# Mixing weights loaded during pooling, a window of two as two products, and tiles placed at multiples of 128 bytes

## The chip, the cores and the metric

The kernel runs on one core of a Trainium2 chip. The metric is the device time of one execution in microseconds (us); lower is better. TensorE's clock has two levels, 1.2 and 2.4 GHz, and the profile shows the granted share of it.

## The reference

Two transformer blocks follow one another on 2048 tokens of width 1024, all in float32. The change lies in the first block's mixer. Its input projection gives two halves of 512 columns: one goes through a state-space scan and a gate, the other, `v`, through pooling in four groups of 128 columns with windows of 2, 4, 8 and 16 tokens. The two halves are normalised, joined and multiplied by `w_out`:

```python
for k, w in enumerate((2, 4, 8, 16)):            # pool_mixer
    ck = cs[:, :, k]                             # cumulative sum of v over tokens
    lower = jnp.pad(ck, ((0, 0), (w, 0), (0, 0)))[:, :L]
    outs.append((ck - lower) / cnt - vf[:, :, k])
p = jnp.einsum('blkc,kcd->blkd', stack(outs), pool_w) * pool_scale
...
mixed = concat([rmsnorm(ys, ssm_norm_g), rmsnorm(yp, pool_norm_g)])
h = h + mixed @ w_out
n2 = rmsnorm(h, norm2_g)
h = h + (silu(n2 @ w_gate) * (n2 @ w_up)) @ w_down     # 1024 -> 2816 -> 1024
```

The second block has a wide projection, chunked band attention, gated linear attention, an output product and a gated addition, with layer norms.

## The kernel before

The kernel is one program of stages that follow each other with a barrier of all engines between them: input projection, state-space scan, pooling with the gate (`gate_and_pool`), mixing (`w_out_stage`), feed-forward, projection with the gated linear attention woven in (`project`), band attention, output block. Within a stage every engine has its own instruction list, written out by hand, and the lists wait for each other by counters: `e.wait_ge(*pooled(k))` holds an engine until event `pooled` was raised k times. An engine works its list strictly in order, so a wait holds everything behind it.

A float32 product is made of three matmuls on rounded parts (`products`, lines 134 to 136): high part by low part, low by high, high by high. Each matmul has a stationary tile of 128x128 (the weights in TensorE's sense, the second argument of the call) and a moving tile of 128x512 (the third). In the trace the moving tile's name stands first, the stationary one's second. Plain float32 matmuls, such as pooling's, are recorded as two.

*Pooling.* `vT` holds `v` with channels on partitions and 16 + 2048 tokens along the free axis. VectorE makes a window's sums by doubling (`window(k)`, line 950: 1 to 4 additions of about 2050 columns) and then p = sums / w - v (line 957). TensorE multiplies p by that group's weights (line 993) in four pieces of 512 tokens. The gate's path runs beside it in the same 16 turns (k, m): transposes of `g_tok` (line 148), ScalarE's copy (925), the gate's product (1002), sigmoid (936), VectorE's product (972). ScalarE also evicts the pooling product (929). In VectorE's list window 0 is made before the loop; the steps of windows 1 to 3 (3, 4 and 5 steps) are dealt out one per turn, but only from the turn in which the window before is being multiplied. TensorE's turn n waits for `pooled(k + 1)` (k = n // 4).

*Mixing.* `w_out` is read in 8 pieces of 128x1024 into a ring of two (`w_st`); ScalarE makes the high part times the norm's gain (line 1109), VectorE the low part (1169); piece k + 2 is fetched when low part k is done. Token tile n of 128 tokens is split likewise (`split_y`), multiplied in 48 matmuls, its sums of squares by a matmul with ones (1229); tile 0's matmuls go piece by piece as the low parts arrive.

*Feed-forward.* 44 steps (two halves of the tokens by 22 slices of the 2816 columns); in each, gate and up take 96 matmuls (moving `n2`, stationary the gate and up weights) and down takes 48 (moving the down weights, stationary `ff`). *Projection.* 112 pieces of 24 matmuls, in 64 of which the moving tile is the weights in a quarter and the stationary one `hT`, and in 48 the other way round.

*Places.* Tiles lie in a partition's bytes one after another, each start rounded up to 32 bytes: from the bottom upwards (the plain ones) or from the top downwards (`side="right"`). The top lies at byte 229344, which is 96 past a multiple of 128; the first tile from the bottom starts at 16512, a multiple of 128. `quarters` (four tiles of 16 KB for loaded and split weights) and `yT`, over which `n2` is laid, hang from the top. A tile's size then decides where the next one starts: `rs2` (64 bytes) stands first at the bottom, `shift` (32 bytes) just below the feed-forward's tiles.

Of the kernel before, what the change touches and what calls it, by code (L numbers as in the profile page):

```python
# [168 lines left out]
def build(nc, t):  # L169
    ctx = ExitStack()  # L170
    with ctx:
        c = Core(nc, ctx, t)
        c.rs2 = c.sb(ctx, "rs2", [P, NT])
        c.h1 = c.scratch("h1", [TOK, D])
        c.h2 = c.scratch("h2", [TOK, D])
        c.u_meta = c.scratch("u_meta", [META, W5])
        c.ident = c.sb(ctx, "ident", [P, P])
        c.cols = c.sb(ctx, "cols", [P, t["cols"].shape[1]])
        with ExitStack() as keep_n:
            with ExitStack() as left:  # L180
                vT = c.sb(left, "vT", [P, NWIN, META + TOK])
                with ExitStack() as keep_u:
                    u_grp = c.sb(keep_u, "u_grp", [P, 2, G, CH, H])
                    early = keep_u.enter_context(ExitStack())
                    tab = ssm_steps(c, keep_u, early)
                    input_projection(c, u_grp, vT, tab)
                    quarters, g_tok = ssm(c, u_grp, tab, early)
                yT = c.sb(keep_n, "yT", [P, KT, TOK], side="right")
                n2 = nc.alloc_sbuf_tensor_at("n2_rounded", [P, KT, 2, 2, W5], F32R,
                                             offset=nc.sbuf_top)  # L190
                gate_and_pool(c, g_tok, vT, yT)
            with ExitStack() as keep:
                w_out_stage(c, yT, n2, quarters)
                acc = c.sb(keep, "ff_acc", [P, HT, D])
                leave = Leaving(c, keep, acc)
                first = feed_forward(c, leave, acc, quarters, n2)
                keep_n.close()
                quarters += [c.quarter(i) for i in (2, 3)]
                p, heads = project(c, leave, quarters, first)
        begun = band_attention(c, p, quarters, heads)  # L200
        output_block(c, quarters, begun)
# [692 lines left out]
        c.stage(gpsimd=gpsimd, scalar=scalar, vector=vector, tensor=tensor)  # L894


def gate_and_pool(c, g_tok, vT, yT):
    t, bank, ident = c.t, c.bank, c.ident
    L = META + TOK
    with ExitStack() as st:  # L900
# [2 lines left out]
        gT = c.sb(st, "gT", [P, 2, W5])  # L903
        sg = c.sb(st, "sg", [P, 2, W5])
        pw = c.sb(st, "pool_w_sb", [P, NWIN, P])
        gw = c.sb(st, "glu_w_sb", [P, 4, P])

        glu_in, pool_in = c.loads(2)
        g_turned, pool_mm, glu_mm = c.events("pe", 3)
        gT_out, yp_out, sigm = c.events("act", 3)  # L910
        doubled, pooled, ys_out = c.events("dve", 3)
# [1 line left out]
        def sync(e):  # L913
            e.dma_start(gw[:, :, :], t["glu_w"]).then_inc(*glu_in.up())
            e.dma_start(pw[:, :, :], t["pool_w"][0].rearrange("k c d -> c k d")).then_inc(
                *pool_in.up())

        def scalar(e):
            for n in range(17):
# [19 lines left out]
        def vector(e):  # L939
            def window(k):  # L940

                w, cur, d, bufs = 2 << k, vT[:, k, :], 1, [win[0][:, :], win[1][:, :]]
                while d < w:
                    nxt, s0 = bufs[0], 2 * d - 1
                    bufs.reverse()
                    if d > 1:
                        e.wait_ge(*doubled(doubled.n))
                    elif k:
                        e.wait_ge(*pooled(k))
                    e.tensor_tensor(nxt[:, s0:L], cur[:, s0:L], cur[:, s0 - d:L - d],  # L950
                                    ALU.add).then_inc(*doubled.up())
                    cur, d = nxt, 2 * d
                    yield
                e.wait_ge(*doubled(doubled.n))
                if k >= 2:
                    e.wait_ge(*pool_mm(4 * (k - 2) + 4))
                e.scalar_tensor_tensor(p[:, k % 2, :], cur[:, META:L], 1.0 / w, vT[:, k, META:L],
                                       ALU.mult, ALU.subtract).then_inc(*pooled.up())
                yield

            for _ in window(0):
                pass
            todo = [x for k in range(1, NWIN) for x in [window(k)] * (k + 2)]
            left = 0
            for n in range(17):
                k, m = divmod(n, 4)
                if m == 0 and k + 1 < NWIN:
                    left += k + 3
                if n >= 1:
                    q, mm_ = divmod(n - 1, 4)  # L970
                    e.wait_ge(*sigm(n))
                    e.tensor_tensor(yT[:, q, mm_ * W5:(mm_ + 1) * W5], gT[:, (n - 1) % 2, :],
                                    sg[:, (n - 1) % 2, :], ALU.mult).then_inc(*ys_out.up())
                for _ in range(2 if m == 3 and left > 1 else 1):
                    if left:
                        next(todo.pop(0))
                        left -= 1

        def tensor(e):
            for n in range(17):  # L980
                k, m = divmod(n, 4)
                if n < 16:
                    if n >= 2:
                        e.wait_ge(*gT_out(n - 1))
                    turns(e, bank(n % 2), [g_tok[:, r // CH, r % CH, k * P:(k + 1) * P]
                                           for r in range(4 * m, 4 * m + 4)],
                          ident).then_inc(*g_turned.up())
                    e.wait_ge(*pooled(k + 1))
                    if n == 0:
                        e.wait_ge(*pool_in(1))  # L990
                    if k:
                        e.wait_ge(*yp_out(n - 3))
                    e.matmul(bank(4 + m), pw[:, k, :], p[:, k % 2, m * W5:(m + 1) * W5], start=True,
                             stop=True).then_inc(*pool_mm.up())
                if n >= 1:
                    m = n - 1
                    e.wait_ge(*gT_out(m + 1))
                    if m == 0:
                        e.wait_ge(*glu_in(1))
                    if m >= 2:  # L1000
                        e.wait_ge(*sigm(m - 1))
                    e.matmul(bank(2 + m % 2), gw[:, m // 4, :], gT[:, m % 2, :], start=True,
                             stop=True).then_inc(*glu_mm.up())

        c.stage(sync=sync, scalar=scalar, vector=vector, tensor=tensor)


def w_out_stage(c, yT, n2, quarters):


    t, bank, ident = c.t, c.bank, c.ident
    NX, NB = 3, 5
    with ExitStack() as st:
        w_hi = c.sb(st, "wout_hi", [P, KT, D], F32R)
        w_lo = c.sb(st, "wout_lo", [P, KT, D], F32R)
        w_st = c.sb(st, "wout_stage", [P, 2, D])
        y_hi = c.sb(st, "y_hi", [P, 2, KT, P], F32R)
        y_lo = c.sb(st, "y_lo", [P, 2, KT, P], F32R)
        sq = c.sb(st, "y_sq", [P, KT, P])
# [8 lines left out]
        g2 = quarters[1][:, 3, :]  # L1028
        slot_of = (0, 1, 2, 3, 0, 1, 2, 4)

        w_in, x_in, h1_st = c.loads(2), c.loads(NX), c.loads(NX, "act")
        z_in = c.loads(5)
        g2_in, gu_in = c.loads(2)
        ones_made, = c.events("pool", 1)
# [6 lines left out]
        def sync(e):  # L1041
# [9 lines left out]
                    e.wait_ge(*z_turned(2 * (i - 4) + 2))  # L1051
                e.dma_start(slots[slot_of[i]], hv[0, i]).then_inc(*z_in[slot_of[i]].up())

            for k in range(KT):
                if k >= 2:
                    e.wait_ge(*w_low(k - 1))
                e.dma_start(w_st[:, k % 2, :], t["w_out"][0, k * P:(k + 1) * P, :]).then_inc(
                    *w_in[k % 2].up())
                if k == 0:
                    fetch(0)  # L1060
            for n in range(1, NT):
                fetch(n)
                if 3 <= n < 7:
                    again(n - 3)
# [15 lines left out]
        def scalar(e):  # L1080
# [24 lines left out]
                                 ACT.Copy).then_inc(*n_high.up())  # L1105

            for k in range(KT):
                e.wait_ge(*w_in[k % 2](k // 2 + 1))
                e.activation(w_hi[:, k, :], w_st[:, k % 2, :], ACT.Copy,
                             scale=c.col("mixg", k)).then_inc(*w_high.up())  # L1110
                if k == 0:
                    split_y(0)
                if k == 2:
                    root(0)
            for n in range(NT):
# [6 lines left out]
                if 8 <= n < 12:  # L1122
                    turn(n - 8)
                e.wait_ge(*h1(4 * n + 4))
                e.wait_ge(*(h1_sq(n) if n else w_low(KT)))
                e.activation(w_st[:, 0, :], xr[:, x, :], ACT.Square,
                             accum_out=rs2[:, n:n + 1]).then_inc(*h1_sq.up())
                e.dma_start(hv[n // CH, n % CH], xr[:, x, :]).then_inc(*h1_st[x].up())
            root_h1(NT)
# [1 line left out]
        def vector(e):  # L1131
# [35 lines left out]
            for k in range(KT):  # L1167
                e.wait_ge(*w_high(k + 1))
                e.scalar_tensor_tensor(
                    w_lo[:, k, :], w_st[:, k % 2, :], c.col("mixg", k), w_hi[:, k, :].bitcast(F32),  # L1170
                    ALU.mult, ALU.subtract).then_inc(*w_low.up())
                if k == 0:
                    split_y(0)
                if k == 2:
                    root(0)
# [93 lines left out]
class Leaving:  # L1269
# [3 lines left out]
    def __init__(self, c, stack, acc):  # L1273
# [5 lines left out]
        self.st6 = c.sb(stack, "st6", [P, HT, 12])  # L1279
        self.mv = c.sb(stack, "mv", [P, HT, 2])  # L1280
        self.rl = c.sb(stack, "rl", [P, HT])
        self.shift = c.sb(stack, "shift", [P, HT])
        self.h2v = by_time(c.h2[:, :])

    def events(self):
# [1765 lines left out]
```

## Time and profile before

| | us |
|---|---|
| median of 3 runs | 3760.46 (3738.39 to 3769.84) |
| profiled execution | 3741.59 |
| its span in the trace | 3739.9 |

```profile
PE 3513.4 (94%) x17364; PEld 2823.2 (75%) x17364; DVE 1718.3 (46%) x2514; ACT 1102.9 (29%) x1860; POOL 506.8 (14%) x618
```

The line gives each engine's busy time, its share of the span and its number of instructions: PE is TensorE's matmuls, PEld its weight loads (which overlap them), DVE VectorE, ACT ScalarE, POOL GpSimd; SP only issues DMAs. Matmuls overlap in their pipeline, so the duration of one (0.39 us) is longer than the distance from its start to the next one's start, here called its period.

How the rows below are read. A row of the stretches view: from:to and its length in us, then busy us and instruction count of PE, PEld, DVE, ACT and POOL, then the granted share of TensorE's clock, the busy share of the DMA engines and GB/s. A row of the timeline: start in us, busy us, engine, line, operation, output<-inputs, shape, count, and in brackets the idle time before it and what ended that. A row of the groups: line, engine, operation, tiles, shapes, count | busy us, mean ns of one | idle us before.

### The profile page before, as it was taken

What the parts mean: (1) busy time and instruction counts of PE and PEld (TensorE: products, weight loads), DVE (VectorE), ACT (ScalarE), POOL (GpSimd) and SP (SyncE); (2) the same over time, 40 slices, a digit from 0 to 9 for tenths busy, and PEclk for the clock granted to TensorE, in tenths of its full rate; (3) what the DMA queues carried; (4) which work ended last, traced back from release to release, by engine and by line L of the source; (5) the groups of instructions that cost most, each with busy time, mean ns of one, the idle gap of its engine ahead of it and who ended that gap; (6) DMA issues with size and microseconds to landing.
All of it is one profiled execution on the core that took longest, in us unless ns stands there. A gap on an engine that the chain in (4) does not pass through costs nothing. (4 is left out here: it accounts for less than half of the span.)

```text
span 3739.9 us, 42878 instructions
## 1 busy us (share of the span) xinstructions
PE 3513.4 (94%) x17364; PEld 2823.2 (75%) x17364; DVE 1718.3 (46%) x2514; ACT 1102.9 (29%) x1860; POOL 506.8 (14%) x618
## 2 busy tenths in 40 slices
PE   9968699999999988999999989999998899999998
PEld 7855387888888876888888877777666688877776
DVE  3255555444444457444444444232133377753333
ACT  4222523211111124111111133333233366632222
POOL 3516000000000002000000003111101066311211
PEclk9989799999999999999999999999998999999999
DMA  3110132411111133111111124343232534341120
GB/s 98 46 40 3 65 123 102 130 51 51 51 51 36 50 96 124 53 49 51 51 51 40 34 97 147 111 133 108 77 118 90 144 89 116 88 164 56 55 74 23
DMA packets 211757, 293.11 MB, mean 78 GB/s; under 512 B 20840, under 2 KB 151424, under 8 KB 209512
## 3 DMA queue, kind: packets, MB, share of 16 engines
q1 hardware_dynamic: 200232, 254.29, 22.5%
q0 software_dynamic: 8480, 27.43, 1.9%
q10 hardware_dynamic: 2848, 8.64, 0.6%
q8 instruction: 139, 2.28, 0.3%
q14 instruction: 58, 0.48, 0.0%
HBM read 226.72 MB, written 66.25 MB: 78 GB/s over the span
## 5 line engine op out<-in xcount | busy, mean ns | idle before, releaser
L134 PE MATMUL bank<-n_rounded,gate_up_lo 128*128 128x512 f32 x1408 | 555.4, 394 | 0.0
L136 PE MATMUL bank<-n_rounded,gate_up_hi 128*128 128x512 f32 x1408 | 555.1, 394 | 0.0
L135 PE MATMUL bank<-n_rounded,gate_up_hi 128*128 128x512 f32 x1408 | 555.1, 394 | 0.0
L1569 DVE TENSOR_TENSOR ff_acc<-ff_acc,bank 128x1024 f32<-128x1024 f32 x352 | 418.7, 1219 | 31.0 <-PE bank L136 7.3
L1557 DVE TENSOR_TENSOR quarter<-quarter,bank 128x512 f32<-128x512 f32 x88 | 60.6, 689 | 638.5 <-PE bank L136 625.3
L136 PEld LDWEIGHTS bank<-n_rounded,gate_up_hi 128*128 128x128 f32 x1408 | 263.5, 187 | 65.2
L134 PEld LDWEIGHTS bank<-n_rounded,gate_up_lo 128*128 128x128 f32 x1408 | 263.7, 187 | 64.9
L135 PEld LDWEIGHTS bank<-n_rounded,gate_up_hi 128*128 128x128 f32 x1408 | 263.6, 187 | 64.8
L134 PE MATMUL bank<-down_hi,ff_lo 128*128 128x512 f32 x704 | 278.2, 395 | 15.8 <-DVE ff_acc L1569 8.5
L135 PE MATMUL bank<-down_lo,ff_hi 128*128 128x512 f32 x704 | 277.0, 393 | 0.0
L136 PE MATMUL bank<-down_hi,ff_hi 128*128 128x512 f32 x704 | 276.4, 393 | 0.0
L157 DVE TENSOR_TENSOR quarter_rounded<-pw_stage,quarter_rounded 128x1024 fp32r<-128x1024 f32 x52 | 72.4, 1392 | 307.6 <-ACT quarter_rounded L2025 307.6
L134 PE MATMUL bank<-quarter_rounded,hT_lo 128*128 128x512 f32 x512 | 207.3, 405 | 0.7 <-DVE quarter_rounded L157 0.7
L135 PE MATMUL bank<-quarter_rounded,hT_hi 128*128 128x512 f32 x512 | 202.9, 396 | 0.0
L136 PE MATMUL bank<-quarter_rounded,hT_hi 128*128 128x512 f32 x512 | 202.7, 396 | 0.0
L1502 ACT ACTIVATE ff_hi<-quarter 128x512 fp32r<-128x512 f32 x88 | 55.6, 632 | 489.8 <-DVE quarter L1557 489.8
L2048 ACT ACTIVATE p_ring<-bank 128x512 f32<-128x512 f32 (+1 forms) x116 | 69.1, 596 | 411.4 <-PE bank L136 395.6
L1341 POOL TENSOR_TENSOR ff_acc<-ff_acc,row_lin_g 128x1024 f32<-128x1024 f32 x16 | 42.4, 2685 | 1035.4 <-ACT ff_acc L1307 1035.4
L134 PEld LDWEIGHTS bank<-down_hi,ff_lo 128*128 128x128 f32 x704 | 133.7, 190 | 45.8 <-DVE ff_acc L1569 9.2
L1492 ACT ACTIVATE down_hi<-quarter 128x1024 fp32r<-128x1024 f32 x44 | 46.6, 1060 | 402.8 <-PE bank L136 402.8
L134 PE MATMUL bank<-hT_hi,quarter_rounded 128*128 128x512 f32 x384 | 155.2, 404 | 0.0
L136 PEld LDWEIGHTS bank<-down_hi,ff_hi 128*128 128x128 f32 x704 | 133.7, 190 | 28.4
(361 smaller groups left out, 7155.9 us busy)
## 6 DMA issues: line engine op xcount, KB each, us to landing
pw_stage<-in_w_in SPq DMA_DIRECT2D x52, 512.0 KB, 4.6
quarter<-in_w_gate SPq DMA_DIRECT2D x44, 512.0 KB, 4.1
quarter<-in_w_up SPq DMA_DIRECT2D x44, 512.0 KB, 5.4
quarter<-in_w_down SPq DMA_DIRECT2D x44, 512.0 KB, 3.5
quarter<-h SPq DMA_DIRECT2D x33, 512.0 KB, 3.9
x_ring<-in_x SPq DMA_DIRECT2D x16, 512.0 KB, 3.6
x_res<-in_x SPq DMA_DIRECT2D x16, 512.0 KB, 3.7
h<-x_res ACTq DMA_DIRECT2D x16, 512.0 KB, 2.6
```

The costliest lines, as they stand in the source:

```text
L134: e.matmul(out, lhs[1], rhs[0], start=first, stop=False)
L135: e.matmul(out, lhs[0], rhs[1], start=False, stop=False)
L136: return e.matmul(out, lhs[0], rhs[0], start=False, stop=last)
L157: return e.tensor_tensor(lo, src, hi.bitcast(F32), ALU.subtract)
L1341: e.tensor_tensor(acc[:, i, :], acc[:, i, :], self.lg[:, :], ALU.mult).then_inc(*self.h_g.up())
L1492: e.activation(wd_hi[:, :], wst[:, 2, :], ACT.Copy).then_inc(*d_high.up())
L1502: e.activation(f_hi[:, J % 2, nh * W5:(nh + 1) * W5], ff[:, nh, :], ACT.Copy).then_inc(*f_high.up())
L1557: e.tensor_tensor(ff[:, nh, :], sil[:, nh, :], bank(2 * nh + 1), ALU.mult).then_inc(*mult.up())
L1569: e.tensor_tensor(both, both, banks[pair][:, :, :], ALU.add).then_inc(*added.up())
L2048: e.activation(o_sb[0:rows, cnt % 2, :], bank(bank_of["product", n, m])[0:rows, :], ACT.Silu if name in ("ag", "gg") else ACT.Copy, scale= ...
```

## The change

1. `gate_and_pool`: SP also loads all of `w_out` (8 pieces of 512 KB) into `w_raw`, a tile on the right, and its list ends with a wait for them. `w_out_stage` splits from `w_raw`; the low part `w_lo` is written over it; the ring, its waits and its DMAs in that stage go, and the square's unused output goes to a tile of its own.
2. Window 0 is no longer made by VectorE. GpSimd scales its weights by 0.5 and -0.5, and TensorE adds two products of `v` itself, shifted by one token. VectorE deals out windows 1 to 3 from the first turn on, one step per turn and two in turn 0; TensorE's turn n waits for `pooled(k)`.
3. `rs2` moves to the right with as many columns as fill the top to a multiple of 128 bytes; `shift` doubles to 64 bytes.

The allocation rules give these starts past a multiple of 128 bytes (moving and stationary tiles of the large products):

| stage | tiles | before | after |
|---|---|---|---|
| input projection | `win_hi`, `win_lo` / `xT` | 64 / 64 | 0 / 0 |
| mixing | `wout_hi`; `wout_lo` / `y_hi`, `y_lo` | 0; 0 / 0 | 64; 0 / 64 |
| feed-forward, gate and up | `n2` / `gate_up` | 96 / 32 | 0 / 0 |
| feed-forward, down | `down` / `ff` | 32 / 32 | 0 / 0 |
| projection | quarters / `hT`, and `hT` / quarters | 96 / 32, 32 / 96 | 0 / 0 |
| output block, output product | quarters; `ow_lo` / `mT` | 96; 0 / 0 | 0; 64 / 64 |
| output block, gate | `og` / `rT` | 0 / 0 | 64 / 64 |

```diff
-        c.rs2 = c.sb(ctx, "rs2", [P, NT])
+        c.rs2 = c.sb(ctx, "rs2", [P, nc.sbuf_top % P // 4], side="right")[:, 0:NT]
...
+                w_raw = c.sb(keep_w, "wout_raw", [P, KT, D], side="right")
+                w_lo = nc.alloc_sbuf_tensor_at("wout_lo", [P, KT, D], F32R, offset=nc.sbuf_top)
+                gate_and_pool(c, g_tok, vT, yT, w_raw)
...
# gate_and_pool, SP and GpSimd
+            for k in range(KT):
+                e.dma_start(w_raw[:, k, :], t["w_out"][0, k * P:(k + 1) * P, :]).then_inc(
+                    *w_in.up())
+            e.wait_ge(*w_in(KT))
+
+        def gpsimd(e):
+            e.wait_ge(*pool_in(1))
+            for i, by in enumerate((0.5, -0.5)):
+                e.tensor_scalar(pw0[:, i, :], pw[:, 0, :], by, None, ALU.mult).then_inc(
+                    *w0_made.up())
# gate_and_pool, VectorE
-            for _ in window(0):
-                pass
             todo = [x for k in range(1, NWIN) for x in [window(k)] * (k + 2)]
-            left = 0
             for n in range(17):
-                k, m = divmod(n, 4)
-                if m == 0 and k + 1 < NWIN:
-                    left += k + 3
...
-                for _ in range(2 if m == 3 and left > 1 else 1):
-                    if left:
+                for _ in range(2 if n == 0 else 1):
+                    if todo:
                         next(todo.pop(0))
-                        left -= 1
# gate_and_pool, TensorE
-                    e.wait_ge(*pooled(k + 1))
-                    if n == 0:
-                        e.wait_ge(*pool_in(1))
-                    if k:
+                    if k == 0:
+                        e.wait_ge(*w0_made(2))
+                        for i in range(2):
+                            lo = META - 1 + i + m * W5
+                            done = e.matmul(bank(4 + m), pw0[:, i, :], vT[:, 0, lo:lo + W5],
+                                            start=i == 0, stop=i == 1)
+                    else:
+                        e.wait_ge(*pooled(k))
                         e.wait_ge(*yp_out(n - 3))
...
# w_out_stage
-        w_lo = c.sb(st, "wout_lo", [P, KT, D], F32R)
-        w_st = c.sb(st, "wout_stage", [P, 2, D])
+        junk = c.sb(st, "h1_junk", [P, D])
...
-            for k in range(KT):
-                if k >= 2:
-                    e.wait_ge(*w_low(k - 1))
-                e.dma_start(w_st[:, k % 2, :], t["w_out"][0, k * P:(k + 1) * P, :]).then_inc(
-                    *w_in[k % 2].up())
-                if k == 0:
-                    fetch(0)
-            for n in range(1, NT):
+            for n in range(NT):
                 fetch(n)
...
-                e.wait_ge(*w_in[k % 2](k // 2 + 1))
-                e.activation(w_hi[:, k, :], w_st[:, k % 2, :], ACT.Copy,
+                e.activation(w_hi[:, k, :], w_raw[:, k, :], ACT.Copy,
                              scale=c.col("mixg", k)).then_inc(*w_high.up())
...
-        self.shift = c.sb(stack, "shift", [P, HT])
+        self.shift = c.sb(stack, "shift", [P, 2 * HT])
```

## Rows read from the trace of the kernel before

**Rows 1.** Busy times by stretch, for pooling, mixing's start, feed-forward, projection with gated attention

```profile
371.86:438.85 66.99, 44.41 (x128) 21.95 (x128) 42.30 (x30) 36.00 (x49) 0.00 (x0) 0.80 0.03 8
...
438.85:472.00 33.15, 18.71 (x51) 13.55 (x52) 16.07 (x18) 14.36 (x14) 0.10 (x1) 0.64 0.50 174
...
650.79:2190.00 1539.21, 1504.27 (x6514) 1216.68 (x6515) 756.25 (x709) 282.51 (x336) 22.66 (x15) 0.99 0.20 61
...
2190.00:3000.00 810.00, 760.10 (x4285) 584.87 (x4283) 259.62 (x519) 287.43 (x595) 107.21 (x131) 0.97 0.35 114
```

**Rows 2.** Timeline of TensorE in the pooling stage: the pooling products that waited

```profile
376.58 2.08 PE L993 MATMUL bank<-pooled,pool_w_sb 128*128 128x512 f32 x2 [3.60 <-DVE pooled L957]
...
404.90 2.08 PE L993 MATMUL bank<-pooled,pool_w_sb 128*128 128x512 f32 x2 [5.70 <-DVE pooled L957]
...
423.50 2.08 PE L993 MATMUL bank<-pooled,pool_w_sb 128*128 128x512 f32 x2 [7.62 <-DVE pooled L957]
```

**Rows 3.** Timeline of VectorE in the pooling stage: products of the gate

```profile
384.43 0.69 DVE L972 TENSOR_TENSOR yT<-gT,sg 128x512 f32<-128x512 f32 x1 [5.56 <-ACT sg L936]
...
401.95 0.69 DVE L972 TENSOR_TENSOR yT<-gT,sg 128x512 f32<-128x512 f32 x1
...
409.44 0.69 DVE L972 TENSOR_TENSOR yT<-gT,sg 128x512 f32<-128x512 f32 x1 [4.59 <-ACT sg L936]
...
418.23 0.69 DVE L972 TENSOR_TENSOR yT<-gT,sg 128x512 f32<-128x512 f32 x1
...
428.04 0.69 DVE L972 TENSOR_TENSOR yT<-gT,sg 128x512 f32<-128x512 f32 x1 [4.59 <-ACT sg L936]
...
437.28 1.29 DVE L972 TENSOR_TENSOR yT<-gT,sg 128x512 f32<-128x512 f32 x2 [2.21 <-ACT sg L936]
```

**Rows 4.** Timeline of all engines at the start of the mixing stage

```profile
442.34 1.15 ACT L1109 ACTIVATE wout_hi<-wout_stage,cols 128x1024 fp32r<-128x1024 f32 x1 [4.52 <-DMA wout_stage<-in_w_out]
...
444.73 1.22 DVE L157 TENSOR_TENSOR y_lo<-yT,y_hi 128x1024 fp32r<-128x1024 f32 x1
...
465.75 1.29 DVE L1169 SCALAR_TENSOR_TENSOR wout_lo<-wout_stage,cols,wout_hi 128x1024 fp32r<-128x1024 f32 x1 [2.50 <-ACT wout_hi L1109]
...
467.09 0.73 PE L134 MATMUL bank<-wout_hi,y_lo 128*128 128x512 f32 x1 [2.82 <-DVE wout_lo L1169]
...
472.23 0.50 PE L1229 MATMUL bank<-ones_col,y_sq 128*128 128x1 f32 x4
```

**Rows 5.** Timeline of TensorE in one step of the feed-forward: where runs begin

```profile
1011.33 0.39 PE L134 MATMUL bank<-n_rounded,gate_up_lo 128*128 128x512 f32 x1
...
1033.73 0.39 PE L134 MATMUL bank<-down_hi,ff_lo 128*128 128x512 f32 x1
...
1044.63 0.39 PE L134 MATMUL bank<-n_rounded,gate_up_lo 128*128 128x512 f32 x1
```

**Rows 6.** Timeline of TensorE in the projection: first product and the 25th

```profile
2249.17 0.40 PE L134 MATMUL bank<-hT_hi,quarter_rounded 128*128 128x512 f32 x1
...
2254.77 0.40 PE L134 MATMUL bank<-hT_hi,quarter_rounded 128*128 128x512 f32 x1
```

**Rows 7.** Timeline of TensorE in the output block: where runs begin and end

```profile
3429.88 0.40 PE L134 MATMUL bank<-quarter_rounded,mT_lo 128*128 128x512 f32 x1
...
3441.06 0.49 PE L148 MATMUL bank<-ident,quarter 128*128 128x128 f32 x3
...
3446.90 0.39 PE L134 MATMUL bank<-og_hi,rT_lo 128*128 128x512 f32 x1
...
3457.78 0.40 PE L134 MATMUL bank<-quarter_rounded,mT_lo 128*128 128x512 f32 x1
```

**Rows 8.** DMA issues of the pooling stage: KB each, us to landing

```profile
pool_w_sb<-in_pool_w SPq DMA_DIRECT2D x1, 256.0 KB, 3.1
```

**Rows 9.** GpSimd's groups by form: count, busy us, mean ns

```profile
L306 POOL TENSOR_TENSOR stage<-tab_small 128x16 f32<-128x16 f32 x12 | 2.6, 220 | 32.0 <-DVE tab_small L436 31.1
...
L2523 POOL CAST quarter_rounded<-quarter 128x512 fp32r<-128x512 f32 x28 | 17.2, 613 | 99.6 <-DMA quarter<-p_k 99.3
```

More of the change, by code:

```diff
@@ L178, in build @@
         c.cols = c.sb(ctx, "cols", [P, t["cols"].shape[1]])
-        with ExitStack() as keep_n:
+        with ExitStack() as keep_n, ExitStack() as keep_w:
             with ExitStack() as left:
@@ L190, in build @@
                                              offset=nc.sbuf_top)
-                gate_and_pool(c, g_tok, vT, yT)
+                w_raw = c.sb(keep_w, "wout_raw", [P, KT, D], side="right")
+                w_lo = nc.alloc_sbuf_tensor_at("wout_lo", [P, KT, D], F32R, offset=nc.sbuf_top)
+                gate_and_pool(c, g_tok, vT, yT, w_raw)
             with ExitStack() as keep:
-                w_out_stage(c, yT, n2, quarters)
+                w_out_stage(c, yT, n2, quarters, w_raw, w_lo)
+                keep_w.close()
                 acc = c.sb(keep, "ff_acc", [P, HT, D])
@@ L894, in ssm_run, with gate_and_pool @@
         c.stage(gpsimd=gpsimd, scalar=scalar, vector=vector, tensor=tensor)
-def gate_and_pool(c, g_tok, vT, yT):
+def gate_and_pool(c, g_tok, vT, yT, w_raw):
     t, bank, ident = c.t, c.bank, c.ident
@@ L905, in gate_and_pool @@
         pw = c.sb(st, "pool_w_sb", [P, NWIN, P])
+        pw0 = c.sb(st, "pool_w0", [P, 2, P])
         gw = c.sb(st, "glu_w_sb", [P, 4, P])
-        glu_in, pool_in = c.loads(2)
+        glu_in, pool_in, w_in = c.loads(3)
+        w0_made, = c.events("pool", 1)
         g_turned, pool_mm, glu_mm = c.events("pe", 3)
@@ L947, in window @@
                         e.wait_ge(*doubled(doubled.n))
-                    elif k:
-                        e.wait_ge(*pooled(k))
+                    elif k > 1:
+                        e.wait_ge(*pooled(k - 1))
                     e.tensor_tensor(nxt[:, s0:L], cur[:, s0:L], cur[:, s0 - d:L - d],
@@ L954, in window @@
                 e.wait_ge(*doubled(doubled.n))
-                if k >= 2:
+                if k == 3:
                     e.wait_ge(*pool_mm(4 * (k - 2) + 4))
@@ L987, in tensor @@
                           ident).then_inc(*g_turned.up())
-                    e.wait_ge(*pooled(k + 1))
-                    if n == 0:
-                        e.wait_ge(*pool_in(1))
-                    if k:
+                    if k == 0:
[6 more added lines that the diff above has]
+                        e.wait_ge(*pooled(k))
                         e.wait_ge(*yp_out(n - 3))
-                    e.matmul(bank(4 + m), pw[:, k, :], p[:, k % 2, m * W5:(m + 1) * W5], start=True,
-                             stop=True).then_inc(*pool_mm.up())
+                        done = e.matmul(bank(4 + m), pw[:, k, :], p[:, k % 2, m * W5:(m + 1) * W5],
+                                        start=True, stop=True)
+                    done.then_inc(*pool_mm.up())
                 if n >= 1:
@@ L1003, in tensor, with w_out_stage @@
                              stop=True).then_inc(*glu_mm.up())
-        c.stage(sync=sync, scalar=scalar, vector=vector, tensor=tensor)
-def w_out_stage(c, yT, n2, quarters):
+        c.stage(sync=sync, gpsimd=gpsimd, scalar=scalar, vector=vector, tensor=tensor)
+def w_out_stage(c, yT, n2, quarters, w_raw, w_lo):
     t, bank, ident = c.t, c.bank, c.ident
@@ L1029, in w_out_stage @@
         slot_of = (0, 1, 2, 3, 0, 1, 2, 4)
-        w_in, x_in, h1_st = c.loads(2), c.loads(NX), c.loads(NX, "act")
+        x_in, h1_st = c.loads(NX), c.loads(NX, "act")
         z_in = c.loads(5)
@@ L1052, in again @@
                 e.dma_start(slots[slot_of[i]], hv[0, i]).then_inc(*z_in[slot_of[i]].up())
-            for k in range(KT):
-                if k >= 2:
-                    e.wait_ge(*w_low(k - 1))
-                e.dma_start(w_st[:, k % 2, :], t["w_out"][0, k * P:(k + 1) * P, :]).then_inc(
-                    *w_in[k % 2].up())
-                if k == 0:
-                    fetch(0)
-            for n in range(1, NT):
+            for n in range(NT):
                 fetch(n)
@@ L1124, in scalar @@
                 e.wait_ge(*h1(4 * n + 4))
-                e.wait_ge(*(h1_sq(n) if n else w_low(KT)))
-                e.activation(w_st[:, 0, :], xr[:, x, :], ACT.Square,
+                if n:
+                    e.wait_ge(*h1_sq(n))
+                e.activation(junk[:, :], xr[:, x, :], ACT.Square,
                              accum_out=rs2[:, n:n + 1]).then_inc(*h1_sq.up())
@@ L1169, in vector @@
                 e.scalar_tensor_tensor(
-                    w_lo[:, k, :], w_st[:, k % 2, :], c.col("mixg", k), w_hi[:, k, :].bitcast(F32),
+                    w_lo[:, k, :], w_raw[:, k, :], c.col("mixg", k), w_hi[:, k, :].bitcast(F32),
                     ALU.mult, ALU.subtract).then_inc(*w_low.up())
```

## The prediction

> **What bounds the kernel now.** I read the busy times of the stages first [rows 1]. TensorE is busy 1504.3 of 1539.2 us in the feed-forward and 760.1 of 810.0 us in the projection, which also holds the gated attention: there the time is the number of products by the period of one. It is busy 44.4 of 67.0 us in the pooling stage and 18.7 of 33.2 us in the first 33 us of the mixing stage, at a granted clock of 0.80 and 0.64: there something else ends last.
>
> Pooling: TensorE's timeline [rows 2] shows where it stands. The pooling product of a window waits for that window's sums: 3.60 us for the first, 5.70 for the third, 7.62 for the fourth. VectorE's products with the gate [rows 3] show the same as steps: six steps from 384.43 to 401.95 us are 2.92 us each, the next, to 409.44, takes 7.49, and the one from 418.23 to 428.04 takes 9.81.
>
> Mixing: ScalarE's first weight split waits 4.52 us for a transfer, the last low part begins at 465.75 us, TensorE waits 2.82 us for it, and tile 0's products are done when the sums of tile 1 run at 472.23 [rows 4], 33.4 us into the stage. The pace is the two-deep ring of weight pieces, each refilled by a DMA that waits for a low part.
>
> Period of a product: inside the feed-forward, 96 gate and up products take from 1011.33 to 1033.73 us, 233.3 ns each, and the 48 down products after them from 1033.73 to 1044.63, 227.1 ns [rows 5]. Same shape, type, clock and no wait in either; what differs are the tiles, and by the places in the table above the first pair lies at 96 (moving) and 32 (weights) past a multiple of 128 bytes, the second at 32 and 32. In the projection 24 products at 32 and 96 take 5.60 us, 233.3 ns [rows 6]. In the output block 48 with both at 0 take 10.88 us, 226.7 ns, and 48 with two of three moving tiles at 96, weights at 0, take 11.18 us, 232.9 ns [rows 7]. So every pair at one place mod 128 runs at about 226.7 and every pair at two places at about 233.3.
>
> **The change, part by part.**
>
> *Sums.* Window 0 leaves VectorE; TensorE makes it from two scaled weights: four more products of 512 columns, each recorded as two. VectorE starts windows 1 to 3 at 371.9, one step per loop turn. Their last sums are ready in turns 1, 5 and 10 and wanted in TensorE's turns 4, 8 and 12, so both long stalls go. From 384.43 to 437.28 us lie 14 turns, 52.85 us; at 2.92 they take 40.9: 12.0 saved [rows 3]. The pace doesn't fall below 2.92: the last three turns to 437.28 hold no sums and still take 9.24 us, by ScalarE's chain of three evictions. What is late next is the first turn. It needs pool_w (3.1 us after its issue, which is the stage's second, [rows 8]), then two GpSimd scalings of 128x128; no such row exists, a 128x16 product takes 220 ns and a 128x512 cast 613 [rows 9], so 0.2 to 0.6 each, 0.4 by size. Products can start near 376.5, as before (376.58), but two windows' worth cost double: at the pace of the stage's start a window's two records span 2.08 us [rows 2], so two more pairs ahead of the first gate cost up to 4.2 us, less once TensorE's clock has risen. I take half, 2.1. Sum **-9.9**; ends -13 (scalings early, products warm) and +11 (below, rival C).
>
> *Weights.* The eight 512 KB loads move to SP's queue in the pooling stage, behind the two small ones with their eight issues, and SP has nothing else to do there. 4.2 MB at the 174 GB/s of the mixing stage's start [rows 1] is 24 us, inside the stage's 57; SP's wait at its end has only the stage's end behind it. In the mixing stage ScalarE then starts its eight splits (1.15 us) at once, VectorE follows with low parts (1.29) [rows 4]. VectorE's own work up to the last low part is 8 x 1.29 and some 2.6 for tile 0's low part (1.22, [rows 4]), its sums of squares and root, 12.9 us; the first split before it and the root's trip over ScalarE put some 2.7 in front and between. So the last low part is done 15.6 us after the stage begins at 438.85, against 28.2 (467.04). TensorE has then 3 + 12 products left, 3.4 us at full clock: 19.1 to 20 against 33.4 now. **-13.2**; ends -6 (all 48 products at twice their period, 21.8 us from the first low parts on, end near 27) and -15. SP also issues the first three token loads earlier; the square no longer waits for the ring. The in-place low part costs nothing: each word is read by the instruction that overwrites it.
>
> *Places.* rs2's move and its 96 bytes put the right-hand tiles at 0; shift's 32 more bytes put gate_up, down, ff and hT at 0. Gate/up: 44 x 96 = 4224 products go from 96/32 to 0/0, 233.3 to 226.7: **-28.2**, none of it covered, as TensorE waits for nothing inside a step; ends 0 and -28.2. Projection: 2688 products from 96/32 or 32/96 to 0/0; at the full difference 17.9, but a third of them lie among attention steps where TensorE waits, and the first products after a break run uneven. I take half: **-9**; ends 0 and -17.9. Mixing: weights' high part and y move from 0 to 64, the low part lies at 0: one of three products becomes a pair at two places. If that one alone pays, it is 256 x 6.6 ns = 1.7, if all three pay, as in the output block, 5.1: **+3**; ends 0 and +5.1. Output block: 96/0 becomes 0/64, still unequal: **0**; end -5.1. Every other stage keeps equal places (input projection 64 to 0, gates of the output 0 to 64).
>
> Sum: -9.9 - 13.2 - 28.2 - 9 + 3 = **-57**. The profiled execution took 3741.6 us; 3741.6 - 57 = 3684. The median of the three runs is 18.9 above it; a median after may fall anywhere in that scatter, so I forecast **3690**.
>
> **Rivals.**
>
> A. *Places do nothing*: the period belongs to the tile pair for another reason (its bank, its order), and only the stages gain: 3741.6 - 23 = 3718, up to 3737 at the median's offset. For it: no row has one pair at two places, and some first products after a break are uneven at equal places. Against: pairs in quite different stages and regions fall into the two periods by their place alone [rows 5 to 7]. This is what the Trainium skill would have: "SBUF — State Buffer" (Specifications) gives lines of 16 bytes, whose starts 0, 32, 64 and 96 all are, and its table under "A bandwidth-pool intuition that's wrong" gives TensorE a second, independent read port for weights. The trace disagrees as far as rows 5 to 7 go. Chance 0.14.
>
> B. *Slower*: what counts is not the place mod 128 but the distance of the two tiles, and the new distances are worse: the 6912 products of feed-forward and projection pay the 6.6 ns once more instead of once less, 240 ns. +46 - 23 = 3765. It decides from 3.3 ns more per product. Against: two pairs at 0/0 and 32/32 with unlike distances both have 227. Chance 0.05.
>
> C. *pool_w lands behind the weights*: the eight loads share the DMA engines with it, and TensorE's first pooling product blocks its queue till then. At worst all 4.2 MB come first, 24 us by the rate above, and the first pooling product starts some 21 us later: pooling stage +11 instead of -9.9, total -36, 3706. For it: its pieces are 512 bytes, the others 4 KB. Against: it is issued first. Chance 0.05.
>
> **Numbers.** Forecast 0.76, A 0.14, B and C 0.05 each. Range: below, the forecast with the whole projection, the output block and no loss in mixing (3684 - 9 - 5 - 3 = 3667), less 5 for the pooling end: 3662. Above, the forecast at the median's offset is 3703; two in ten may lie outside, so it reaches into A, 3728. One per cent is what a measurement can tell here: 3722.9. Forecast, C and a third of A are below it: faster 0.80; the rest of A and some of B: same 0.16; slower 0.04.
>
> **What would show it.** Pooling: no wait of TensorE for sums after the first product, stage of 55 to 58 us. Mixing: first split of weights within 1 us of the stage's start, last low part by 16 us. Feed-forward: 96 gate products in 21.8 us, and 32.6 us a step instead of 33.3. Wrong if the gate products still take 233 ns (A), more (B), if the first pooling product starts after 380 us (C), or if TensorE stays at half clock through tile 0 of the mixing.

## The result and the profile after

Median after 3721.97 us (3716.82 to 3746.89, 20 runs), before 3749.68 us in the same session (3738.39 to 3769.84, 20 runs); ratio 0.9926, 95% interval 0.9909 to 0.9942, so 22 to 34 us faster. The forecast was 3690 in a range of 3662 to 3728: the time lies in the range, but the gain does not reach what was forecast. It is 28 us by the medians and 19.4 us by the profiled executions (3741.59 and 3722.24 us), where the sum gave 57.

Busy times of the changed kernel by stretch, in the columns and the order of [rows 1]: pooling, the first 33.15 us of mixing, the feed-forward, and 810 us of the projection.

```profile
372.08:430.95 58.87, 45.03 (x136) 21.05 (x136) 37.70 (x28) 35.63 (x49) 1.94 (x2) 0.88 0.22 81
430.95:464.10 33.15, 28.09 (x119) 22.99 (x120) 22.50 (x31) 17.54 (x21) 0.10 (x1) 0.86 0.27 95
629.70:2166.00 1536.30, 1501.44 (x6513) 1218.56 (x6512) 756.35 (x709) 281.70 (x336) 22.77 (x15) 0.99 0.20 61
2166.00:2976.00 810.00, 760.44 (x4254) 583.86 (x4253) 256.73 (x515) 285.42 (x589) 103.53 (x127) 0.96 0.35 114
```

The pooling stage is 58.9 us long instead of 67.0, and in the mixing's first 33 us TensorE has 119 matmuls behind it instead of 51. Feed-forward and projection hardly moved: the feed-forward has as many matmuls and is 2.9 us shorter, and in 810 us of the projection 4254 matmuls run instead of 4285.

TensorE, GpSimd and VectorE in the pooling stage, beside [rows 2] and [rows 3]:

```profile
374.45 2.31 DVE L965 TENSOR_TENSOR win_b<-win_a 128x2061 f32<-128x2061 f32 x1
...
375.71 1.94 POOL L930 TENSOR_SCALAR pool_w<-pool_w_sb 128x128 f32<-128x128 f32 x2 [10.16 <-DMA pool_w_sb<-in_pool_w]
...
377.71 3.78 PE L1000 MATMUL bank<-vT,pool_w 128*128 128x512 f32 x4 [4.51 <-POOL pool_w L930]
...
387.15 0.69 DVE L981 TENSOR_TENSOR yT<-gT,sg 128x512 f32<-128x512 f32 x1 [10.39 <-ACT sg L951]
...
412.98 0.60 PE L148 MATMUL bank<-ident,g_tok 128*128 128x128 f32 x4
...
413.51 0.69 DVE L981 TENSOR_TENSOR yT<-gT,sg 128x512 f32<-128x512 f32 x1
414.12 2.29 DVE L972 SCALAR_TENSOR_TENSOR pooled<-win_b,vT 128x2048 f32<-128x2048 f32 x1
416.43 0.69 DVE L981 TENSOR_TENSOR yT<-gT,sg 128x512 f32<-128x512 f32 x1
420.69 0.69 DVE L981 TENSOR_TENSOR yT<-gT,sg 128x512 f32<-128x512 f32 x1 [3.57 <-ACT sg L951]
...
416.46 2.07 PE L1005 MATMUL bank<-pooled,pool_w_sb 128*128 128x512 f32 x2 [2.88 <-DVE pooled L972]
```

The waits of 5.70 and 7.62 us are gone; from 387.15 to 416.43 ten turns take 2.93 us each. One wait for sums is left, 2.88 us, and it lengthens one turn to 4.26. VectorE did two sums at the start and then stood idle for 10.39 us.

Mixing, beside [rows 4]: the first split, the last five low parts (one merged row), the sums of tile 1, before which tile 0's matmuls lie.

```profile
430.99 1.15 ACT L1113 ACTIVATE wout_hi<-wout_raw,cols 128x1024 fp32r<-128x1024 f32 x1 [1.05 <-PEq L99]
...
439.43 6.07 DVE L1174 SCALAR_TENSOR_TENSOR wout_lo<-wout_raw,cols,wout_hi 128x1024 fp32r<-128x1024 f32 x5 [0.87 <-ACT wout_hi L1113]
...
449.81 0.50 PE L1234 MATMUL bank<-ones_col,y_sq 128*128 128x1 f32 x4
```

The stage begins at 430.95 us; the first split waits for no transfer, the last low part is done 14.6 us into the stage, tile 0 after 18.9 us instead of 33.4.

TensorE in a step of the feed-forward, 24 matmuls of the projection, and the 48 of the output product, beside [rows 5 to 7]:

```profile
1023.58 0.40 PE L134 MATMUL bank<-n_rounded,gate_up_lo 128*128 128x512 f32 x1
...
1045.97 0.39 PE L134 MATMUL bank<-down_hi,ff_lo 128*128 128x512 f32 x1
...
1056.87 0.40 PE L134 MATMUL bank<-n_rounded,gate_up_lo 128*128 128x512 f32 x1
...
2219.93 0.40 PE L134 MATMUL bank<-hT_hi,quarter_rounded 128*128 128x512 f32 x1
...
2225.51 0.39 PE L134 MATMUL bank<-hT_hi,quarter_rounded 128*128 128x512 f32 x1
...
3354.52 0.39 PE L134 MATMUL bank<-quarter_rounded,mT_lo 128*128 128x512 f32 x1
...
3365.77 1.03 PE L148 MATMUL bank<-ident,quarter 128*128 128x128 f32 x8
```

96 gate and up matmuls take 22.39 us, 233.2 ns each, with both tiles at 0 past a multiple of 128; the step takes 33.29 us as before. The 24 of the projection take 5.58 (232.5 ns), the 48 of the output product 11.25 (234.4).

### The profile page after: what moved, and what is told of

Its sections match the earlier page's. It is cut to its first block and busy times, and to the rows that moved or that the text cites. A ratio compares the mean times of both kernels' runs of the same rounds, so it can differ in the third digit from the quotient of the medians.

```text
span 3720.5 us, 42892 instructions
## 1 busy us (share of the span) xinstructions
PE 3513.3 (94%) x17372; PEld 2825.4 (76%) x17372; DVE 1712.9 (46%) x2512; ACT 1101.5 (30%) x1860; POOL 507.2 (14%) x620
## 5 line engine op out<-in xcount | busy, mean ns | idle before, releaser
L1574 DVE TENSOR_TENSOR ff_acc<-ff_acc,bank 128x1024 f32<-128x1024 f32 x352 | 418.6, 1219 | 28.2 <-PE bank L136 4.3
```

The costliest lines, as they stand in the source:

```text
L1574: e.tensor_tensor(both, both, banks[pair][:, :, :], ALU.add).then_inc(*added.up())
```

## The experiments

**The theory after the result.** In the rows before, every slow pair differed and every fast pair agreed; what I had chosen was the modulus. The starts of the tiles, worked out anew from their sizes and now taken past a multiple of 256 bytes (moving / stationary), with the mean period in ns (start to start of consecutive matmuls of a pair, gaps over 260 ns left out; between some 700 and 4200 of them in each cell), for the kernels before and after and, of the experiments below, e4 and e5:

| tiles | before | after | e4 | e5 |
|---|---|---|---|---|
| `n2` / gate, up | 224 / 32: 233.3 | 128 / 0: 233.2 | 128 / 128: 226.7 | 128 / 128: 226.8 |
| `down` / `ff` | 32 / 32: 227.2 | 0 / 0: 227.1 | 128 / 128: 226.8 | 128 / 0: 232.5 |
| quarters / `hT` | 224 / 32: 233.3 | 128 / 0: 232.6 | 128 / 128: 227.5 | 128 / 128: 227.6 |
| `hT` / quarters | 32 / 224: 229.9 | 0 / 128: 232.7 | 128 / 128: 227.3 | 128 / 128: 227.4 |
| quarters, `ow_lo` / `mT` | 224, 0 / 0: 233.0 | 128, 192 / 192: 234.2 | 128, 128 / 128: 226.8 | 128, 192 / 192: 234.2 |
| `wout_hi`, `wout_lo` / `y` | 0, 0 / 0: 228.1 | 192, 128 / 192: 229.1 | 128, 128 / 128: 227.8 | 192, 128 / 192: 229.1 |
| `og` / `rT` | 0 / 0: 226.7 | 192 / 192: 226.7 | 128 / 128: 226.7 | 192 / 192: 226.7 |

The granted clock is 1.00 in every stretch of matmuls whose period is read from lines here, so the clock is not the cause. The table leaves out the input projection (equal places in all five kernels, 227.6 to 227.8 ns) and `oq` / `pT` of the output block (equal in all, 228.0 to 231.0 ns): these come 12 at a time behind a wait of about 1 us, and behind such a break the first matmuls are uneven (224 to 240 ns; twelve in a piece of the kernel before, eight in one of e4) before they settle at 226 to 227. Tiles that hang from the top lie at 224 before and at 128 after, those from the bottom at 32 or 0 before and at 0 or 192 after: the change made those of feed-forward and projection equal mod 128 and left them 128 apart mod 256. A modulus above 512 is excluded: the stationary blocks of one pair lie 512 bytes apart in the tile, and in the fast pairs the period is 226 to 227 ns for all of them.

The slow pairs have more than one level. In the kernel before, `hT` / quarters takes 233.3 ns a matmul in its first 192, from which [rows 6] come, and about 229.0 in nearly all of the 960 after them, at the same places and the same clock. Here 24 of these take 5.49 us:

```profile
2340.44 0.39 PE L134 MATMUL bank<-hT_hi,quarter_rounded 128*128 128x512 f32 x1
...
2345.93 0.39 PE L134 MATMUL bank<-hT_hi,quarter_rounded 128*128 128x512 f32 x1
```

So a pair at two places is slow in every row, but by how much is not settled by the places alone.

Theory: a matmul is fast where both tiles start at one place mod 256 (or 512). Rival: tiles on the right side are slow wherever they lie, since every slow pair so far has one.

**One part at a time.** The kernel before with one part of the change each: the first with only `gate_and_pool`'s window 0 and its new order of sums, the second with only the weights loaded whole, the third with only these two lines:

```
-        c.rs2 = c.sb(ctx, "rs2", [P, NT])
+        c.rs2 = c.sb(ctx, "rs2", [P, nc.sbuf_top % P // 4], side="right")[:, 0:NT]
...
-        self.shift = c.sb(stack, "shift", [P, HT])
+        self.shift = c.sb(stack, "shift", [P, 2 * HT])
```

> The kernel before with the window sums alone changed. Theory (the three parts add up, each worth what its stage shows): the pooling stage takes 58 to 60 us instead of 67.0, the mixing stage is as before, the whole -7 to -9 us (ratio 0.9976 to 0.9981). Rival (the stage only gets shorter because the weights' loads keep the DMA engines busy, or what it saves comes back as a later start of the mixing): within 2 us of before.

Sums alone: 0.9988 (0.9964 to 1.0011). The stage takes 58.85 us instead of 66.99:

```profile
373.10:431.95 58.85, 45.15 (x136) 21.13 (x136) 37.69 (x28) 35.61 (x49) 1.99 (x2) 0.88 0.03 10
```

The DMA engines are busy for 0.03 of it here and for 0.22 in the changed kernel, at the same length, so the loads neither help nor hurt. From the stage's start to the first mixing matmul it is 8.1 us shorter, and the mixing after that 0.4 us longer: hardly anything is given back. The interval of the whole (14 us faster to 4 slower) holds the stage's 8 and doesn't show them by itself.

> The kernel before with the mixing weights alone loaded whole. Theory: pooling stage unchanged (67.0 us), tile 0 of the mixing done 18 to 20 us into the stage instead of 33.4, so -13 to -15 us; the low part now lies at 480 past a multiple of 512 bytes and y at 0, which costs the mixing's 768 products 1 to 2 us: whole -11 to -14 us (ratio 0.9963 to 0.9971). Rival (what ends last in the pooling stage becomes the loads): pooling stage longer by 2 us or more, and the whole above -10 us.

Weights alone: 0.9969 (0.9948 to 0.9989), some 12 us faster. The pooling stage takes 66.8 us (390.1 to 456.9), so the loads cost it nothing, and tile 0 of the mixing is done 18.9 us into the stage (GpSimd's first instruction of that stage, and the sums of tile 1):

```profile
456.92 0.10 POOL L1077 MEMSET ones_col<- 128x1 f32 x1 [73.37 <-POOLq L99]
...
475.85 0.50 PE L1228 MATMUL bank<-ones_col,y_sq 128*128 128x1 f32 x4
```

The mixing behind tile 0 takes 2.4 us more: in this kernel the low part lies 32 bytes from `y`, and the matmuls of the mixing take 231.4 ns in the mean instead of 228.1.

> The kernel before with the places alone moved to multiples of 128 bytes. Theory 512 (a product is at 227 ns where moving tile and weights lie at one place past a multiple of 512 bytes, or of 256, and at some 233 where they don't): the pairs of feed-forward and projection are 480 and 32 before and 384 and 0 after, so unequal in both: feed-forward -1 to -3 us, projection +3 to +5, whole 0 to +4 us (ratio 1.000 to 1.001). Rival (the forecast's rule, equality mod 128): gate products 226.7 ns, whole -37 us (ratio 0.990). Rival (tiles on the right side are slow wherever they lie): as theory 512.

Places alone: 0.9995 (0.9975 to 1.0015), no change. 96 gate and up matmuls take 22.39 us, as in the changed kernel:

```profile
1029.65 0.40 PE L134 MATMUL bank<-n_rounded,gate_up_lo 128*128 128x512 f32 x1
...
1052.04 0.39 PE L134 MATMUL bank<-down_hi,ff_lo 128*128 128x512 f32 x1
```

Gate matmuls 233.2 ns, projection 232.5, output product 234.2, as in the changed kernel. By stage: feed-forward -3.0 us, projection +1.0. The forecast's rule is refuted; theory and rival stand.

**All pairs at one place.** The changed kernel, with three tiles larger or added:

```
+        c.sb(st, "pad_mix", [P, 112])
         w_hi = c.sb(st, "wout_hi", [P, KT, D], F32R)
...
-        self.shift = c.sb(stack, "shift", [P, 2 * HT])
+        self.shift = c.sb(stack, "shift", [P, 112])
...
+        c.sb(st, "pad_out", [P, 112])
         g_hi = c.sb(st, "og_hi", [P, KT, D], F32R)
```

> The changed kernel with 384 bytes of padding ahead of the feed-forward's and the projection's tiles and 448 ahead of the mixing's and the output block's, so that weights and moving tiles lie at one place (384) past a multiple of 512 bytes in all four. Theory 512: gate products 226.7 to 227.2 ns instead of 233.2 (4224 of them, -26), projection 227 to 228 instead of 232.6 (2688, -13 to -15), output block 227 instead of 234 (768, -5.5), mixing -1.5: -46 to -49 us against the changed kernel, ratio to before 0.979 to 0.981. Rival (tiles on the right side are slow wherever they lie: every slow pair so far has one): gate products stay at 233 ns, ratio as the changed kernel's, 0.992 to 0.994.

Ratio to before 0.9813 (0.9782 to 0.9844), median 3675.52 us. A step of its feed-forward:

```profile
1002.97 0.39 PE L134 MATMUL bank<-down_hi,ff_lo 128*128 128x512 f32 x1
...
1013.85 0.39 PE L134 MATMUL bank<-n_rounded,gate_up_lo 128*128 128x512 f32 x1
...
1035.61 0.39 PE L134 MATMUL bank<-down_hi,ff_lo 128*128 128x512 f32 x1
```

96 gate and up matmuls in 21.76 us, the step in 32.64: the 21.8 and 32.6 that the prediction had promised to the change itself. Against the profiled execution before, stages move by -28.5 us (feed-forward, up to the last gate matmul), -13.0 (projection), -6.1 (output block). The same tiles on the same side are fast now, so the rival falls.

**256 or 512, and a fast pair made slow.** The changed kernel with `shift` at 48 columns (128 bytes more) and 128 bytes ahead of `ff_hi`:

```
-        self.shift = c.sb(stack, "shift", [P, 2 * HT])
+        self.shift = c.sb(stack, "shift", [P, 48])
...
+        c.sb(st, "pad_ff", [P, 32])
         f_hi = c.sb(st, "ff_hi", [P, 2, HALF], F32R)
```

> The changed kernel with 128 bytes of padding ahead of the feed-forward's and the projection's tiles (weights of gate and up, and both parts of the projection's input, now 128 past a multiple of 512, n2 and the quarters still at 384: the two differ by 256), and 128 more between the down weights (128) and ff (256). Theory 256 (equality mod 256 is enough): gate products 226.7 ns and projection 227 to 228; theory 512: both stay at 232 to 234. Both theories: the down products, equal in every kernel so far and at 227, become unequal by 128 and rise to 232 to 234 ns. Rival (tiles on the right side are slow, those of the left fast, and the padded kernel was faster for another reason): down products stay at 227, as both of their tiles lie on the left.

```profile
1018.72 0.39 PE L134 MATMUL bank<-n_rounded,gate_up_lo 128*128 128x512 f32 x1
...
1040.49 0.40 PE L134 MATMUL bank<-down_hi,ff_lo 128*128 128x512 f32 x1
...
1051.65 0.39 PE L134 MATMUL bank<-n_rounded,gate_up_lo 128*128 128x512 f32 x1
```

This kernel was run once (3694.02 us), so only its trace is read. 96 gate matmuls in 21.77 us with tiles 256 apart: equality mod 256 is enough. The 48 down matmuls, both tiles on the left, now 128 apart, take 11.16 us (232.5 ns) instead of 10.90. So one kernel shows the rule in both directions.

**What is left in the pooling stage.** The padded kernel, with five sums instead of two in VectorE's first turn (`range(5 if n == 0 else 1)`), to use the 10.39 us in which it stood idle:

> The padded kernel (weights and moving tiles at one place mod 512) with the first five window sums in VectorE's first turn of the pooling stage instead of two: VectorE stands idle there for 10.4 us, and in the changed kernel the last window's sums come 2.9 us late. Theory (the turns' pace of 2.93 us comes from ScalarE's chain, and only the late turn of 4.26 us is shortened): TensorE's wait for the last window goes, pooling stage -1.3 to -1.5 us, whole ratio to before 0.979 to 0.981. Rival (the whole wait of 2.9 us is on the path): -2.9 us. Rival (the early sums hold up the first product with the gate): stage same or longer.

0.9827 (0.9793 to 0.9861), not faster than the padded kernel. The late window's wait is gone, but the first product starts 7.4 us into the stage (389.04, the stage began at 381.63) instead of 5.6, every turn comes later, and the stage takes 60.1 us. GpSimd's two scalings, count and min/median/max in ns:

```profile
L930 POOL TENSOR_SCALAR pool_w<-pool_w_sb x2: 1356/1844/2332, 385.3 to 386.7; 128x128 f32<-128x128 f32 x2
```

The product that waits for them:

```profile
389.04 3.78 PE L1000 MATMUL bank<-vT,pool_w 128*128 128x512 f32 x4 [6.79 <-POOL pool_w L930]
```

1.36 and 2.33 us with VectorE adding all the while; in the changed kernel 1.44 beside a sum and 0.52 after the last one. The third outcome, that the early sums hold up the start, is what happened, by a way that I had not named: through GpSimd. Two kernels test that. In the first VectorE starts its sums a turn later (`range(0 if n == 0 else 2 if n < 4 else 1)`); in the second the five sums stay and the two scalings move to ScalarE:

```
+                    if n == 0:
+                        e.wait_ge(*pool_in(1))
+                        for i, by in enumerate((0.5, -0.5)):
+                            e.activation(pw0[:, i, :], pw[:, 0, :], ACT.Copy, scale=by).then_inc(
+                                *w0_made.up())
```

> The padded kernel with VectorE's first two window sums moved out of the first turn of the pooling stage (two a turn in turns 1 to 3 instead), so that GpSimd scales the two weights of window 0 with VectorE idle. In the kernel with five sums in the first turn the scalings took 1.36 and 2.33 us, in the changed kernel 1.44 beside a sum and 0.52 after it. Theory (GpSimd's scaling is held up by a sum that VectorE runs at the same time): both scalings take 0.50 to 0.55 us and the first pooling product starts 4.6 to 4.8 us into the stage instead of 5.6. Rival (the first scaling is slow because it is GpSimd's first instruction of the stage, or because of the loads): still some 1.4 and 0.5 us, 5.6 us.

```profile
L930 POOL TENSOR_SCALAR pool_w<-pool_w_sb x2: 520/533/546, 383.9 to 384.4; 128x128 f32<-128x128 f32 x2
```

0.52 and 0.55 us, and the first product, at 384.98, starts 4.6 us into the stage (it began at 380.35): the hold-up is VectorE's sum. This kernel (one run, 3690.28 us) is no gain: its sums come late in turn, and the stage takes 63.8 us.

> The padded kernel with five window sums in VectorE's first turn and window 0's two weights scaled on ScalarE instead of GpSimd (ScalarE is idle there from 1.7 to 9.4 us into the stage). Theory: the scalings take 0.2 to 0.3 us each and are not held up by VectorE, the first pooling product starts 4.1 to 4.5 us into the stage (5.6 in the changed kernel, 7.4 with five sums and GpSimd), TensorE doesn't wait for the last window, pooling stage 55.5 to 57 us (58.9 in the changed kernel), ratio to before 0.978 to 0.982. Rival (ScalarE is slowed by VectorE's sums as GpSimd is): first product after 7 us, stage 59 us or more.

```profile
380.40:437.32 56.92, 44.57 (x136) 19.92 (x136) 38.06 (x28) 35.85 (x51) 0.00 (x0) 0.90 0.23 84
```

That is the whole stage; its two scalings:

```profile
L938 ACT ACTIVATE pool_w<-pool_w_sb x2: 293/302/310, 384.2 to 384.5; 128x128 f32<-128x128 f32 x2
```

They take 0.30 us each beside VectorE's sums, the first product starts at 384.80, 4.4 us into the stage, and the stage takes 56.9 us. Ratio 0.9789 (0.9758 to 0.9820), median 3674.06 us: the best of all, ahead of both kernels of the case; its lead over the padded one (0.9813) is inside the intervals and rests on the stage's 2 us.

## Why the prediction was wrong

By the profiled executions, in us:

| term | predicted | measured |
|---|---|---|
| sums, pooling stage | -9.9 | -8.1 |
| weights, to tile 0 of mixing | -13.2 | -14.5 |
| rest of mixing (places) | +3 | +0.7 |
| feed-forward (places) | -28.2 | -3.1 |
| projection (places) | -9 | +4.3 |
| output block (places) | 0 | +1.2 |
| all the rest | 0 | +0.1 |
| sum | -57 | -19.4 |

**Places: the step that failed.** "So every pair at one place mod 128 runs at about 226.7 and every pair at two places at about 233.3": the rows said which pairs were equal, and 128 was my choice. The pairs of [rows 5 to 7] are either equal in full or differ by 32 or 64 bytes mod 256, so they agree with 128, 256 and 512 alike; I took the number that the change uses, and that was no evidence. With the modulus at 256 the same working gives about 0 for the change and the forecast's own -28 for e4, where feed-forward measured -28.5 and projection -13.0 (inside the -9 with ends 0 and -17.9). The output block stayed unequal under either modulus, as forecast; its +1.2 is mostly its 768 matmuls at 234.2 ns instead of 233.0 (0.9). Of the feed-forward's -3.1 the gate matmuls explain 4224 x 0.1 ns = 0.4; the rest came with the places too (-3.0 in e3) and was not traced.

The projection's term had a second fault. It took all 2688 products at 233.3 ns from 24 of them [rows 6], but the 1152 of `hT` / quarters stand at 229.9 in the mean, so even at one place all of them could give some 14 us and not 17.9. The change took these 1152 to 232.7 and the other 1536 from 233.3 to 232.6, which makes +2.0 of the measured +4.3. It was +1.0 in e3, with the same pairs. In the four kernels with all pairs at one place (e4, e6, e7 and e8) the stage moved by -13.0, -14.1, -10.7 and -10.9, so some 3 us of this stage can't be put down to places.

**Rival A** had the outcome (3718 to 3737) and not the reason: place does count. The page of the Trainium skill named there, "SBUF — State Buffer" (section "Who interferes with whom"), gives TensorE two independent read ports and says that it never waits on anyone; it names no effect of a tile's place, and by it 384 bytes of padding would have changed nothing. In e4 the padding took the gate matmuls from 233.2 to 226.7 ns, and the measurement decides. I gave A 0.14; the point against it in the text, that pairs "fall into the two periods by their place alone", held as much for 256 as for 128, which I didn't ask.

**Weights: right.** First split 0.04 us after the stage begins (within 1 forecast), last low part by 14.6 us (15.6), tile 0 at 18.9 us (19 to 20), and the loads cost the pooling stage nothing. The forecast's own times give 13.4 to 14.3 us for this term, not the 13.2 that it carried. TensorE's granted clock was 0.86 over the stage's first 33 us instead of 0.64; it ran 119 matmuls there instead of 51.

**Sums: right in kind, 1.8 us short.** Two terms. The scalings, put at 0.4 us each by size from [rows 9], took 1.44 and 0.52: I priced GpSimd without asking what VectorE does at that time. And "ready in turns 1, 5 and 10 and wanted in TensorE's turns 4, 8 and 12" compared two clocks: TensorE runs two turns ahead of VectorE (it turns the gate's tile of its turn 12 at 412.98, VectorE's product of turn 10 begins at 413.51), so that the last sums, made in turn 10, came 2.88 us late and cost that turn 1.3 us. Products could start at 376.5 by the text; they did at 377.7.

**C and B** didn't come: the first pooling product started 5.6 us into the stage and not after 380 us, and no pair rose to 240 ns.

**The sum and the median.** The sum alone (3684) misses the profiled time after by 38 us: 25.1 from the feed-forward and 13.3 from the projection, the other terms cancel to within 1. The 6 us added for the median's offset make it 32; no such offset came (3721.97 the median, 3722.24 the profiled execution).

## What to carry to other kernels

When rows fall into two classes by an address, list every modulus that divides them the same way, and price the change for each; one that is only suggested by the change gets a chance of its own. Then see whether the new addresses agree under all of them: here 384 bytes more ahead of the feed-forward's and the projection's tiles were worth some 44 us by the stages of two traces (26.9 in feed-forward, 17.3 in projection, this one within some 3). And a price for an engine's short step holds only beside the neighbour it had in that row: look at what the other engines run where it is put.

## What the runs showed of the hardware

- A matmul of 128x512 on rounded float32 takes 226.7 ns, once a run of them has settled, where moving and stationary tile start at one place past a multiple of 256 bytes; 256 apart is as good as equal. Where they are 32, 64 or 128 apart it is slower at the same granted clock (1.00, the level of 2.4 GHz), mostly at 232 to 234 ns, but 229.0 in most of `hT` / quarters before (64 apart), whose first 192 took 233.3 at the same places. With two of three moving tiles off, all three together cost as much as or more than three off (234.2 ns a matmul in the output product after); with one of three off it is 229.1 (64 apart, mixing after) or 231.4 (32 apart, the kernel with the weights alone). So the cost is not a simple count of unequal pairs, and how it comes about stays open.
- GpSimd's 128x128 scaling takes 0.52 us alone and 1.36 to 2.33 us beside VectorE's additions of 2.3 us; ScalarE's takes 0.30 beside the same. The Trainium skill's "SBUF — State Buffer" (section "Who interferes with whom") says that a VectorE instruction with two SBUF inputs and a GpSimd instruction that reads SBUF exclude each other for a whole instruction; the 2.33 us, the length of one of VectorE's sums, agrees.
- The 20 times of the kernel before span 31 us. The traces show a part of such differences ahead of the change: in the kernel with the weights alone the pooling stage begins 18 us later (390.1 us) than in the changed kernel (372.1), though the work before it is the same. From 250 to 300 us, in the state-space part, its granted clock was 0.53 instead of 0.77, and TensorE did 113 matmuls instead of 164 (the changed kernel, then the one with the weights alone):

```profile
250.00:300.00 50.00, 34.29 (x164) 20.48 (x162) 30.32 (x60) 15.28 (x25) 23.00 (x33) 0.77 0.05 8
```

```profile
250.00:300.00 50.00, 35.78 (x113) 20.14 (x113) 24.79 (x50) 11.37 (x16) 17.55 (x26) 0.53 0.06 8
```

So a part's worth is read from its own stage in two traces, and times of whole runs need many of them.
